# Cached keys stored with the head dimension on the partitions and loaded by whole pages, in a two-layer decoder step

## The chip, the cores and the metric

The kernel runs on one core of a Trainium2 chip. The metric is the device time of one launch in microseconds (us). Three runs of the kernel before took 2064.03, 2058.04 and 2050.94 us, so the median is 2058.04 us. The engines are named as the profile names them: PE is TensorE (PEld its weight loads), DVE is VectorE, ACT is ScalarE, POOL is GpSimd, SP is SyncE. SPq, ACTq and POOLq are the queues on which these engines issue transfers (DMAs).

## The reference, cut to what matters

One step of a decoder for a prompt of 256 tokens and 8 sequences of 8 new tokens each (64 sample tokens). Layer 0 is a gated linear attention, layer 1 a forgetting attention ("fox") with 8 heads of 128; each is followed by a mixture of 64 experts. The change touches only the sample part of the fox attention. Each of the 8 sequences has 1024 past tokens, kept in a cache of pages of 128 tokens, and a page table says which 8 pages are a sequence's:

```python
past = (cache_k[page_table].reshape(db, past_len, FOX_HEADS, FOX_HD),      # 8 x 1024 x 8 x 128 floats
        cache_v[page_table].reshape(db, past_len, FOX_HEADS, FOX_HD), ...)
s = jnp.einsum('bqhd,bkhd->bhqk', q[:, a:b], k[:, :nk]) * scale            # q: the 8 new tokens
s = s + fq[..., None] - fk[:, :, None, :]                                  # forget bias of query and key
p = jax.nn.softmax(jnp.where(mask, s, -jnp.inf), axis=-1)
outs.append(jnp.einsum('bhqk,bkhd->bqhd', p, v[:, :nk]))
```

All is float32. One sequence has 4.19 MB of cached keys and as many bytes of cached values, so the stage reads 67.1 MB from the cache.

## The kernel before

The program is written by hand for each engine, and the order of the work on an engine is the order of its code. Around the change it has these stages: the router and experts of layer 0; the product that makes keys and values of the new tokens (`kv`, four column blocks); the queries (`w_q`); the fox attention; its output product (`fox_wo`, two column blocks of 2.1 MB); the residual on DVE; the router and experts of layer 1.

Weights and pages share one buffer in SBUF, `ring`, of nine units of 8 KB on each partition. In the fox stage units 0 to 3 hold values and units 4 to 7 hold keys, one sequence in all, so there is no second buffer for either. A *group* is half of the heads (4 of 8) of one sequence: `GROUPS` is 16, group g is sequence `g // 2` and half `s = g % 2`. A page in the cache is 128 rows (tokens) of 8 heads x 128 floats, 4 KB a row. `load_pages` on SP takes, for one sequence, first the numbers of its eight pages out of SBUF into registers (`value_load`, L671), then the eight half pages of keys of half 0 (each 128 rows of 2 KB, 256 KB), the eight of values of half 0, the keys of half 1, and the values of half 1. A half page of keys waits until PE has turned the half page that lay there (`kt_full`), the values of a half wait until the values of the same half of the sequence before have been used (`fo_full`). All of it stands in one queue, so that what waits holds up what is behind it.

For one group PE transposes the eight half pages of keys, four heads each (`turn_keys`, L2551); ACT and DVE copy the result from PSUM to `kt_sb` in turn (`keys_turned`, L1341 and L1969); then PE makes the scores (`page_scores`, L2565), with the four heads side by side on the array, 32 columns each. DVE adds the forget bias and takes the maximum (`old_scores` for the first 512 keys, `new_scores` for the rest, L1999 to L2013), ACT takes the exponential (`exponents`, L1345), PE turns the probabilities (`turn_probs`, L2582), ACT copies them (`probs_turned`, L1351), and PE multiplies them with the values (`values`, L2597 and L2601). The softmax and the values of group g are done among the keys of group g + 1. One of the 16 parts of the prompt's attention (`prompt_scores`, `prompt_turn`, `prompt_values`) is done in each group as well.

The forget bias of the keys is fetched from DRAM by POOL in `fetch_bias`: for each group four DMAs, each of which writes one row of 1032 floats to eight partitions (32 KB). ACT fetches the gate and the router's weights at the start of the stage and the modulation of the experts at its end.

At the end of the stage `fox_wo` is loaded into the units of the keys. PE makes its first two products for the prompt rows, then the values of the last group, then the rest of the products; the residual on DVE (L1499) begins when the last group's output is turned (`turn_out`, L2609) and copied (L1987).

```python
for j in range(PAGES):                       # load_pages, for half 0 and then half 1
    if not first:
        sp.wait_ge(kt_full, b * 16 + (8 * half + j - 15))
    sp.dma_start(key_page(half, j), rows[:, half * 512:(half + 1) * 512])
...
sp.wait_ge(fo_full, b * 2 + (half - 1))      # then the eight half pages of values of that half
```

Of the kernel before, what the change touches and what calls it, by code (L numbers as in the profile page):

```python
# [8 lines left out]
ALU = mybir.AluOpType  # L9
ACT = mybir.ActivationFunctionType  # L10
AX = mybir.AxisListType.X
ds = bass.ds
# [164 lines left out]
def laid_out(inputs):  # L177
# [11 lines left out]
    arrays["exp_w"] = np.concatenate(halves, axis=-1)  # L189
    return arrays  # L190
# [8 lines left out]
def hybrid_trunk_step(nc, W, O):  # L199
# [18 lines left out]
    with ctx:  # L218
# [142 lines left out]
        kt_sb = carve(4 * 512, 4, 512)  # L361
# [22 lines left out]
        sc = ln_flat[:, 0:CTX]  # L384
        kv_rows = kt_sb
# [7 lines left out]
        def key_page(half, j):  # L393

            return ring_pair(4 + 2 * half)[:, j, :]
# [14 lines left out]
        for g in range(GROUPS):  # L410
            fox_pe += ["ps_full"] + ["ogT_full"] * (g >= 2) + ["pt_full"] * (3 * (g >= 1)) + ["p_turned", "po_full"]
            fox_act += ["exp_ready"] * (g >= 1) + ["p_exp_ready"] + ["pt_act"] * (2 * (g >= 1))
            fox_act += ["p_T_ready", "o_prompt_done"]
            fox_dve += ["p_max_ready"] + ["og_done"] * (g >= 2) + ["pt_dve"] * (g >= 1) + ["p_norm_ready", "sc_half"]
            fox_dve += ["og_ready"] * (g >= 1) + ["kn_ready"] * (g + 1 < GROUPS) + ["max_ready"]
        fox_pe += ["ogT_full"] + ["pt_full"] * 3 + ["ogT_full"]
        fox_act += ["exp_ready"] + ["pt_act"] * 2
        fox_dve += ["og_done", "pt_dve", "og_ready", "og_done"]
# [64 lines left out]
        kt_full, fo_full = sem("kt_full"), sem("fo_full")  # L483

        def plan():
# [35 lines left out]
            for half in range(2):  # L521
                wr.take(("fox_v", half), 2, (fo_full, GROUPS - 1 + half), loads=0)
            for half in range(2):
                wr.take(("fox_k", half), 2, (kt_full, 8 * GROUPS - 8 + 8 * half), loads=0)
# [79 lines left out]
        def _(sp):  # L604
# [64 lines left out]
            def load_pages(b, first=False):  # L669

                page = [sp.value_load(pages[0:1, ds(b * PAGES + j, 1)], min_val=0,  # L671
                                      max_val=W["cache_k"].shape[0] - 1) for j in range(PAGES)]
                for half in range(2):
                    if first:
                        free_units(("fox_k", half))
                    for j in range(PAGES):
                        if not first:
                            sp.wait_ge(kt_full, b * 16 + (8 * half + j - 15))
                        rows = W["cache_k"][ds(page[j], 1)].rearrange("o r h d -> (o r) (h d)")
                        sp.dma_start(key_page(half, j), rows[:, half * 512:(half + 1) * 512])\  # L680
                          .then_inc(sem(f"k_landed{half}{j}"), 16)
                    if first:
                        free_units(("fox_v", half))
                    else:
                        sp.wait_ge(fo_full, b * 2 + (half - 1))
                    for j in range(PAGES):
                        rows = W["cache_v"][ds(page[j], 1)].rearrange("o r h d -> (o r) (h d)")
                        sp.dma_start(ring_pair(2 * half)[:, j, :], rows[:, half * 512:(half + 1) * 512])\
                          .then_inc(sem(f"v_landed{half}"), 16)
# [22 lines left out]
            with sp.Fori(1, DB) as b:  # L712
                load_pages(b)
            for j in range(2):
                load_linear(("fox_wo", j), W["fox_w_o"], j)
# [234 lines left out]
        def _(act):  # L950
# [386 lines left out]
            def keys_turned(g, j):  # L1337
                act.wait_ge(kt_full, 8 * g + j + 1)
                if 8 * g + j >= 4:
# [1332 lines left out]
```

## Time and profile before

| what | us |
|---|---|
| runs, median (lowest to highest) | 2058.04 (2050.94 to 2064.03) |
| span of the profiled execution | 2061.4 |
| PE busy | 1673.2 (81%) |
| DVE busy | 686.2 (33%) |
| ACT busy | 310.8 (15%) |
| POOL busy | 354.5 (17%) |
| transposes of cached keys, PE L2551, 512 matmuls | 76.5 |
| copies of turned keys, DVE L1969 (64) and ACT L1341 (64) | 44.2 and 37.5 |

The profile is one execution, whose span is 3.4 us above the median of the runs. Busy time of PE is the time in which a matmul is under way; matmuls overlap. The chain that ended last is shared over the whole span, so it doesn't tell what binds a single stage; that is read from windows of time. All times below are counted from the start of the span.

### The profile page before, as it was taken

The numbers are of one execution on the slowest core, as the hardware profiler recorded it, in microseconds if no ns is written. First come the engines' busy times: TensorE is split into PE (matmuls) and PEld (weight loads), VectorE is DVE, ScalarE is ACT, GpSimd is POOL, SyncE is SP. The second block draws the span as 40 slices with busy tenths as digits, with TensorE's granted clock in tenths as the row PEclk, the third lists the DMA queues.
The fourth block names the chain that finished last, engine by engine and source line by source line (L and its number), as shares of the span: only waits on it lengthen the run. The fifth ranks groups of instructions, "written<-read, shape, count | busy, mean of one in ns | idle before, by whom it ended". The sixth has DMA issues, their size and how long they took to land. (4 is left out here: it accounts for less than half of the span.)

```text
span 2061.4 us, 33965 instructions
## 1 busy us (share of the span) xinstructions
PE 1673.2 (81%) x13033; PEld 1022.7 (50%) x13034; DVE 686.2 (33%) x1821; ACT 310.8 (15%) x665; POOL 354.5 (17%) x453
## 2 busy tenths in 40 slices
PE   5997988597788887775699998887687899887775
PEld 3455654354455554443355677664344455544432
DVE  0211235611413331221612265646412333331126
ACT  0121211111101111000001244331011011110110
POOL 3000100122212222221000222100122222222220
PEclk8998999699999999998789999998799999999997
DMA  9378882799999999994923599995599999999966
GB/s 330 145 289 324 312 333 97 300 421 422 424 383 388 417 420 407 402 393 161 361 67 139 186 289 341 317 352 217 211 424 424 409 420 404 422 418 410 409 261 229
DMA packets 132059, 674.12 MB, mean 327 GB/s; under 512 B 28111, under 2 KB 40527, under 8 KB 91620
## 3 DMA queue, kind: packets, MB, share of 16 engines
q1 hardware_dynamic: 84880, 570.20, 70.2%
q10 hardware_dynamic: 21604, 55.96, 8.1%
q0 software_dynamic: 25456, 46.27, 6.2%
q8 instruction: 87, 1.43, 0.3%
q14 instruction: 32, 0.26, 0.0%
HBM read 651.03 MB, written 46.94 MB: 339 GB/s over the span
## 5 line engine op out<-in xcount | busy, mean ns | idle before, releaser
L2346 PE MATMUL bank<-ring,work 128*64 128x256 f32 x4128 | 485.9, 388 | 109.7 <-DMA ring<-in_exp_w 107.2
L2346 PEld LDWEIGHTS bank<-ring,work 128*64 128x64 f32 x4128 | 328.3, 140 | 304.2 <-issue 120.3
L2358 PE MATMUL bank<-ring,work 128*64 128x512 f32 x1032 | 251.6, 605 | 63.6 <-DVE work L1782 60.4
L813 POOL DMA_INDIRECT work<-u_d,work x128 | 129.4, 1011 | 773.4 <-DVE work L1750 425.3
L2074 PE MATMUL bank<-ring,uT 128*128 128x512 f32 (+1 forms) x896 | 255.9, 501 | 6.7 <-DVE u L1499 4.2
L1750 DVE COPY work<-work 128x1 int32<-128x1 int32 (+1 forms) x128 | 19.3, 153 | 658.1 <-ACT work L1198 657.4
L2074 PEld LDWEIGHTS bank<-ring,uT 128*128 128x128 f32 (+1 forms) x896 | 118.5, 168 | 135.0 <-issue 113.8
L820 POOL DMA_INDIRECT pair_d<-work x128 | 133.1, 1040 | 114.2 <-issue 75.5
L2358 PEld LDWEIGHTS bank<-ring,work 128*64 128x64 f32 x1032 | 73.9, 136 | 151.4 <-issue 146.6
L1192 ACT COPY work<-bank 128x512 f32<-128x512 f32 x128 | 75.0, 586 | 368.0 <-PE bank L2358 367.9
L1198 ACT ACTIVATE work<-bank 128x128 f32<-128x128 f32 x128 | 35.5, 277 | 532.7 <-PE bank L2346 532.7
L2338 PE MATMUL bank<-ident,work 128*128 128x128 f32 x516 | 97.5, 312 | 15.0 <-DMA work<-u_d,work 15.0
L2338 PEld LDWEIGHTS bank<-ident,work 128*128 128x128 f32 x516 | 72.4, 209 | 65.5 <-issue 60.7
L2551 PE MATMUL bank<-ident,ring 128*128 128x128 f32 x512 | 76.5, 286 | 17.7 <-DMA ring<-in_cache_k 11.9
L1747 DVE COPY work<-bank 128x512 f32<-128x512 f32 x128 | 87.1, 680 | 1.3 <-PE bank L2338 1.3
L2096 PE MATMUL bank<-ring,cT 128*32 128x128 f32 x1792 | 62.0, 298 | 24.7 <-DMA ring<-in_ada_w 15.8
L2551 PEld LDWEIGHTS bank<-ident,ring 128*128 128x128 f32 x512 | 58.9, 145 | 30.4 <-DMA ring<-in_cache_k 21.0
L2096 PEld LDWEIGHTS bank<-ring,cT 128*32 128x32 f32 x1792 | 54.0, 121 | 33.4 <-DMA ring<-in_ada_w 17.4
L795 POOL DMA_DIRECT2D mod_d<-ada_out x24 | 16.9, 705 | 252.3 <-DVEq L1423 252.3
L1420 DVE TENSOR_TENSOR ada_out<-bank,ada_bias 128x128 f32<-128x128 f32 x28 | 8.2, 291 | 150.2 <-PE bank L2096 115.1
L2353 PE MATMUL bank<-ident,work 128*128 128x128 f32 x129 | 42.4, 329 | 18.8 <-DVE work L1780 9.4
L1782 DVE COPY work<-bank 128x128 f32<-128x128 f32 x128 | 37.3, 291 | 54.1 <-PE bank L2353 54.1
(361 smaller groups left out, 1696.9 us busy)
## 6 DMA issues: line engine op xcount, KB each, us to landing
ring<-in_exp_w SPq DMA_DIRECT2D x128, 2048.0 KB, 21.3
ring<-in_exp_w SPq DMA_DIRECT2D x128, 1024.0 KB, 20.8
ring<-in_ada_w SPq DMA_DIRECT2D x24, 2048.0 KB, 11.7
ring<-in_cache_k SPq DMA_DIRECT2D x128, 256.0 KB, 6.8
ring<-in_cache_v SPq DMA_DIRECT2D x128, 256.0 KB, 7.3
ring<-in_gla_w_in SPq DMA_DIRECT2D x6, 2048.0 KB, 17.0
ring<-in_kv_w_mod SPq DMA_DIRECT2D x4, 2048.0 KB, 11.8
work<-pair_d ACTq DMA_DIRECT2D x4, 2048.0 KB, 9.6
```

The costliest lines, as they stand in the source:

```text
L813: pool.indirect_dma_start(out=xg[:, s, :], out_offset=None, in_=u_d, in_offset=bass.IndirectOffsetOnAxis(ap=xi[:, s:s + 1], axis=0), bound ...
L820: pool.indirect_dma_start(out=pair_d, out_offset=bass.IndirectOffsetOnAxis(ap=yi[:, s:s + 1], axis=0), in_=y_sb[:, s, :], in_offset=None, ...
L1192: act.copy(y_sb[:, s, :], psum[3 + s][:, :]).then_inc(sem("y_ready"), 1)
L1747: dve.tensor_copy(xT[:, s, :], psum[3 + s][:, :]).then_inc(sem("xT_ready"), 1)
L1782: dve.tensor_copy(hT[:, s, :], psum[s][:, 2 * P:3 * P]).then_inc(sem("hT_ready"), 1)
L2074: ins = mm(out, uT[:, c, t0:t0 + r], ring_pair(unit)[:, c, cols], start=(c == 0), stop=(c == KT - 1), skip_group_check=(t == ST))
L2096: ins = mm(psum[adas.bank(n)][32 * i:32 * i + 32, 0:P], cT[:, c, :], ring_pair(unit)[:, c, i * P:(i + 1) * P], start=(c == 0), stop=(c == ...
L2338: ins = pe.transpose(psum[3 + s][:, j * P:(j + 1) * P], xg[:, s, j:512:4], ident[:, :])
L2346: ins = mm(psum[s][64 * c:64 * c + 64, 0:2 * P].rearrange("p (a n) -> p a n", a=2), xT[:, s, j * P + 64 * half:j * P + 64 * half + 64], gu ...
L2353: pe.transpose(psum[s][:, 2 * P:3 * P], hs[:, s, :], ident[:, :]).then_inc(event, 1)
L2358: ins = mm(psum[3 + s][64 * c:64 * c + 64, :], hT[:, s, 64 * f:64 * f + 64], w[:, f, c * 512:(c + 1) * 512], start=(f == 0), stop=(f == 1) ...
L2551: ins = pe.transpose(psum[j % 2][:, i * P:(i + 1) * P], key_page(s, j)[:, i * P:(i + 1) * P], ident[:, :])
```

## The change

The host writes the cached keys in another layout, `(page, head dimension, head, token)`, so that a page comes with the head dimension on the 128 partitions and 4 KB (8 heads x 128 tokens) on each. A page of values is also fetched whole, 4 KB on a partition. `turn_keys`, `keys_turned`, `kt_sb` and the semaphore `kt_full` are gone: `page_scores` uses a page as it lands, for both halves of the heads at once, into four PSUM banks. SP loads for a sequence eight whole pages of keys (512 KB each; page j waits until page j of the sequence before has been scored, `s_full`), then eight pages of values, of which the first waits until both halves of the sequence before have used their values (`fo_full`). For the last sequence `fox_wo` is loaded between its keys and its values. The loops on PE, DVE and ACT go over sequences instead of groups: the softmax of a sequence, for both halves, and its values follow its own keys and stand ahead of the keys of the next sequence. A second score buffer lies in unit 8 of `ring`, and a second buffer of turned probabilities in what was `kt_sb`.

```diff
+    arrays["cache_k"] = np.ascontiguousarray(inputs["cache_k"].transpose(0, 3, 2, 1)).reshape(-1, HD, FH * PAGE)
+    arrays["cache_v"] = np.ascontiguousarray(inputs["cache_v"]).reshape(-1, PAGE, FH * HD)
...
-                for half in range(2):
-                    for j in range(PAGES):
-                        if not first:
-                            sp.wait_ge(kt_full, b * 16 + (8 * half + j - 15))
-                        sp.dma_start(key_page(half, j), rows[:, half * 512:(half + 1) * 512])\
-                          .then_inc(sem(f"k_landed{half}{j}"), 16)
...
-                    else:
-                        sp.wait_ge(fo_full, b * 2 + (half - 1))
-                    for j in range(PAGES):
-                        sp.dma_start(ring_pair(2 * half)[:, j, :], rows[:, half * 512:(half + 1) * 512])\
-                          .then_inc(sem(f"v_landed{half}"), 16)
+                for j in range(PAGES):
+                    if not first:
+                        sp.wait_ge(s_full, b * PAGES + (j - PAGES + 1))
+                    sp.dma_start(key_page(j), W["cache_k"][ds(page[j], 1)].rearrange("o p n -> (o p) n"))\
+                      .then_inc(sem(f"k_landed{j}"), 16)
+                if last:
+                    for j in range(2):
+                        load_linear(("fox_wo", j), W["fox_w_o"], j)
+                for j in range(PAGES):
+                    elif not first and j == 0:
+                        sp.wait_ge(fo_full, b * 2)
+                    sp.dma_start(value_page(j), W["cache_v"][ds(page[j], 1)].rearrange("o p n -> (o p) n"))\
+                      .then_inc(sem(f"v_landed{j}"), 16)
...
+            def page_scores(b, j):
+                pe.wait_ge(sem(f"k_landed{j}"), 16 * (b + 1))
+                for s in range(2):
+                    for i in range(4):
+                        ins = mm(psum[2 * s + j // 4][32 * i:32 * i + 32, (j % 4) * P:(j % 4 + 1) * P], qz[:, s, i, :],
+                                 key_page(j)[:, (4 * s + i) * P:(4 * s + i + 1) * P], start=True, stop=True,
+                                 tile_position=(0, 32 * i), skip_group_check=True)
+                ins.then_inc(s_full, 1)
...
+            for b in range(DB - 1):
+                keys_of(b)
+                values(2 * b)
+                prompt_values(2 * b + 1)
+                values(2 * b + 1)
+            keys_of(DB - 1)
+            units = [weights_landed(pe, ("fox_wo", 0))]
+            pe.wait_ge(sem("sc_ready"), GROUPS)
             product(("fox_wo", 0, 0), 0, units[0])
-            turn_probs(GROUPS - 1)
+            prompt_values(GROUPS - 1)
             units.append(weights_landed(pe, ("fox_wo", 1)))
             product(("fox_wo", 1, 0), 0, units[1])
+            values(GROUPS - 2)
             values(GROUPS - 1)
```

The order of PE in the middle of the stage, before: rows of one group. L2551 turns keys, L2565 scores them, L2582 and L2587 turn the probabilities of the group before, L2533 belongs to the prompt, L2597 and L2601 are the values of the group before (a row's "x8" counts instructions).

```order
L2551 MATMUL bank<-ident,ring 128x128 x4
L2565 MATMUL bank<-work 32x128 x8
L2575 MATMUL bank<-work 32x8 x4
L2582 MATMUL bank<-ident,ln 128x128 x8
L2587 MATMUL bank<-ident,ln 8x128
L2551 MATMUL bank<-ident,ring 128x128 x8
L2565 MATMUL bank<-work 32x128 x8
L2533 MATMUL bank<-ln 128x128 x2
L2551 MATMUL bank<-ident,ring 128x128 x8
L2565 MATMUL bank<-work 32x128 x8
L2597 MATMUL bank<-ring,work 32x128 x32
L2601 MATMUL bank<-work 32x128 x4
```

The same place in the change: the end of one sequence's keys (L2560), then its own probabilities (L2579, L2586) and its own values (L2599, L2603); L2546, L2532 and L2538 belong to the prompt.

```order
L2560 MATMUL bank<-ring,work 32x128 x8
L2532 MATMUL bank<-work 128x256
L2579 MATMUL bank<-ident,ln 128x128 x8
L2579 MATMUL bank<-ident,ring 128x128 x8
L2586 MATMUL bank<-ident,ln 8x128
L2586 MATMUL bank<-ident,ring 8x128
L2538 MATMUL bank<-ln 128x128 x2
L2599 MATMUL bank<-ring,work 32x128 x32
L2603 MATMUL bank<-work 32x128 x4
L2546 MATMUL bank<-ln,work 128x128 x2
L2599 MATMUL bank<-ring,work 32x128 x32
L2603 MATMUL bank<-work 32x128 x4
```

The transposes of keys are gone, and between the last scores of a sequence and its values no keys of a later group stand any more.

The order of SP at the end of the stage, before: the last keys and values in the loop, then `fox_wo`, then the first experts of layer 1.

```order
L680 DMA ring<-in_cache_k 128x512
L688 DMA ring<-in_cache_v 128x512 x8
L712 REGISTER_ALU
L712 COMPARE_AND_BRANCH
L624 DMA ring<-in_fox_w_o 128x4096 x2
L640 DMA ring<-in_exp_w 128x4096
```

The same place in the change.

```order
L688 DMA ring<-in_cache_k 128x1024
L634 DMA ring<-in_fox_w_o 128x4096 x2
L698 DMA ring<-in_cache_v 128x1024 x8
L650 DMA ring<-in_exp_w 128x4096
L655 DMA ring<-in_exp_w 128x2048
```

`fox_wo` has moved ahead of the last values, which are now the last transfer that the attention waits for.

The order of PE at the end of the stage, before: the products of `fox_wo` are L2074, the last group's values L2597 and L2601, the turned output L2609.

```order
L2609 MATMUL bank<-ident,work 128x128
L2074 MATMUL bank<-ring,uT 128x512 x8
L2582 MATMUL bank<-ident,ln 128x128 x8
L2587 MATMUL bank<-ident,ln 8x128
L2074 MATMUL bank<-ring,uT 128x512 x8
L2597 MATMUL bank<-ring,work 32x128 x32
L2601 MATMUL bank<-work 32x128 x4
L2074 MATMUL bank<-ring,uT 128x512 x8
L2609 MATMUL bank<-ident,work 128x128
L2074 MATMUL bank<-ring,uT 128x512 x8
L2074 MATMUL bank<-ring,uT 64x256 x32
```

The same place in the change: the products are L2079, the values L2599 and L2603, the turned output L2611.

```order
L2079 MATMUL bank<-ring,uT 128x512 x8
L2546 MATMUL bank<-ln,work 128x128 x2
L2079 MATMUL bank<-ring,uT 128x512 x8
L2599 MATMUL bank<-ring,work 32x128 x32
L2603 MATMUL bank<-work 32x128 x4
L2599 MATMUL bank<-ring,work 32x128 x32
L2603 MATMUL bank<-work 32x128 x4
L2079 MATMUL bank<-ring,uT 128x512 x8
L2611 MATMUL bank<-ident,work 128x128 x2
L2079 MATMUL bank<-ring,uT 128x512 x8
L2079 MATMUL bank<-ring,uT 64x256 x32
```

Two groups' values stand there instead of one, and no probabilities are turned between the first two products.

## Rows read from the trace of the kernel before

**Rows 1.** Windows: busy us (count) by engine, clock, DMA share, GB/s.

```profile
1600.00:1640.00 40.00, 32.30 (x206) 18.28 (x207) 13.27 (x37) 3.45 (x8) 10.28 (x10) 1.00 1.01 423
1225.00:1287.00 62.00, 54.31 (x895) 43.40 (x888) 37.02 (x97) 25.04 (x55) 12.97 (x25) 0.97 1.05 342
1168.00:1372.00 204.00, 179.44 (x2922) 145.01 (x2925) 125.02 (x324) 87.24 (x189) 36.30 (x70) 0.97 0.99 315
```

**Rows 2.** Transfers, 1225 to 1287 us: GB/s in 40 slices of 1.55 us.

```profile
GB/s 350 389 389 386 367 383 222 226 295 383 390 385 383 366 302 244 208 385 387 395 369 375 312 249 193 369 366 350 391 385 371 385 262 261 286 391 387 385 371 369
```

**Rows 3.** Transfers issued from 1168 to 1372 us: count, KB each, us to landing.

```profile
ring<-in_cache_v SPq DMA_DIRECT2D x120, 256.0 KB, 7.5
ring<-in_cache_k SPq DMA_DIRECT2D x112, 256.0 KB, 7.2
ring<-in_fox_w_o SPq DMA_DIRECT2D x2, 2048.0 KB, 12.9
mscale<-bias_d POOLq DMA_DIRECT2D x28, 32.2 KB, 6.1
mshift<-bias_d POOLq DMA_DIRECT2D x28, 32.2 KB, 6.3
```

**Rows 4.** Transfers from 1371 to 1381 us, when `fox_wo` and experts are loaded.

```profile
DMA packets 545, 4.28 MB, mean 428 GB/s; under 512 B 57, under 2 KB 57, under 8 KB 316
```

**Rows 5.** SP's issues in order of time: start, us, count.

```profile
1168.10 4.22 SPq L688 DMA_DIRECT2D ring<-in_cache_v  x8
...
1226.58 3.65 SPq L688 DMA_DIRECT2D ring<-in_cache_v  x8
1236.03 4.44 SPq L680 DMA_DIRECT2D ring<-in_cache_k  x8
...
1360.46 4.49 SPq L688 DMA_DIRECT2D ring<-in_cache_v  x8
1365.16 7.09 SPq L624 DMA_DIRECT2D ring<-in_fox_w_o  x2
```

**Rows 6.** Groups of instructions: busy us, mean ns, then idle time before them.

```profile
L2551 PE MATMUL bank<-ident,ring 128*128 128x128 f32 x512 | 76.5, 286 | 17.7 <-DMA ring<-in_cache_k 11.9 <-DVE work L1969 3.4 <-ACT work L1341 1.2
L1969 DVE COPY work<-bank 128x512 f32<-128x512 f32 x64 | 44.2, 690 | 15.0 <-PE bank L2551 13.8
```

**Rows 7.** PE in order of time: scores, values, and four transposes at either clock.

```profile
1244.35 0.63 PE L2551 MATMUL bank<-ident,ring 128*128 128x128 f32 x4
...
1249.91 0.64 PE L2565 MATMUL bank<-work 128*32 128x128 f32 x16
...
1252.31 0.42 PE L2601 MATMUL bank<-work 8*32 8x128 f32 x8
...
1257.88 1.06 PE L2551 MATMUL bank<-ident,ring 128*128 128x128 f32 x4
```

**Rows 8.** One group from its last scores to its values, in order of time.

```profile
1241.52 0.75 DVE L2008 SCALAR_TENSOR_TENSOR ln<-bank,work,mshift 128x512 f32<-128x512 f32 x1 [0.57 <-PE bank L2565]
...
1243.18 2.28 POOL L923 DMA_DIRECT2D mshift<-bias_d  x4 [1.81 <-DVE ln L2009]
1243.30 0.16 DVE L2013 TENSOR_TENSOR stat<-stat 128x1 f32<-128x1 f32 x1
...
1244.73 1.16 ACT L1345 ACTIVATE ln<-ln,stat 128x1032 f32<-128x1032 f32 x1
...
1246.73 1.07 ACT L1351 COPY work<-bank 128x512 f32<-128x512 f32 x2 [0.36 <-PE bank L2582]
...
1250.37 2.02 PE L2597 MATMUL bank<-ring,work 128*32 128x128 f32 x64
```

**Rows 9.** The end of the stage, in order of time.

```profile
1378.88 8.83 PE L2074 MATMUL bank<-ring,uT 128*128 128x512 f32 x16 [1.59 <-DMA ring<-in_fox_w_o]
...
1397.73 7.13 PE L2074 MATMUL bank<-ring,uT 128*128 128x512 f32 x16
...
1405.12 1.27 DVE L1499 SCALAR_TENSOR_TENSOR u<-mgate,bank 128x512 f32<-128x512 f32 x2
```

More of the change, by code:

```diff
@@ L711, in _ @@
             load_pages(0, True)
-            with sp.Fori(1, DB) as b:
+            with sp.Fori(1, DB - 1) as b:
                 load_pages(b)
-            for j in range(2):
-                load_linear(("fox_wo", j), W["fox_w_o"], j)
+            load_pages(DB - 1, last=True)
             load_experts(1)
@@ L2038, in _ @@
+            out_turned(DB - 1)
             residual(2, "fox_wo", 4)
@@ L2578, in turn_probs, with new_scores @@
+            def new_scores(b):
+                if b:
+                    wait(pe, "og_done", b)
+                for s in range(2):
+                    for i in range(4):
+                        mm(psum[7][32 * i:32 * i + 32, s * DT:(s + 1) * DT], qz[:, s, i, :], kn[:, s, i, :],
+                           start=True, stop=True, tile_position=(0, 32 * i), skip_group_check=True)
             def turn_probs(g):
@@ L2638, in _, with turn_out, keys_of @@
-            turn_out(GROUPS - 2)
-            units = [weights_landed(pe, ("fox_wo", j)) for j in range(1)]
-            wait(pe, "o_prompt_done", GROUPS)
+            def turn_out(b):
+                wait(pe, "og_ready", 2 * b + 2)
+                for s in range(2):
+                    ins = pe.transpose(psum[7][:, (1 + 2 * s) * P:(2 + 2 * s) * P], og[:, s, :], ident[:, :])
+                ins.then_inc(signal("ogT_full"), 1)
+            def keys_of(b):
+                page_scores(b, 0)
+                prompt_scores(2 * b)
+                page_scores(b, 1)
+                if b:
+                    turn_out(b - 1)
+                page_scores(b, 2)
+                page_scores(b, 3)
+                prompt_turn(2 * b)
+                page_scores(b, 4)
+                new_scores(b)
+                page_scores(b, 5)
+                page_scores(b, 6)
+                prompt_values(2 * b)
+                page_scores(b, 7)
+                prompt_scores(2 * b + 1)
+                turn_probs(2 * b)
+                turn_probs(2 * b + 1)
+                turn_new_probs(b)
+                prompt_turn(2 * b + 1)
```

301 lines of the change are left out of this document (127 added, 174 removed).

## The prediction

> **What bounds the kernel now.** I read first the windows, to find what is full in the fox stage. From 1168 to 1372 us PE is busy 179.4 of 204 us, and the transfer engines are busy for 0.99 of it while they move only 315 GB/s [rows 1]. Beside it stands a window of experts, whose loads are runs of 8 and 16 KB: just as full, and 423 GB/s. So the stage is full of transfers that go slowly, and PE, though it looks busy, is second: its transposes of keys sat idle before them 17.7 us in all, most of it for the keys to land [rows 6].
>
> Then the strip of transfers in a steady stretch, to see why they go slowly [rows 2]. There are two things in it. On the plateaus the rate is 385 to 391 GB/s, call it 388: that is what half pages with runs of 2 KB reach. And there are four dips to about 200 to 300 GB/s, each some 5 us wide. They follow the fetches of the forget bias: POOL issues four from 1243.18 to 1245.46 us [rows 8], and slices 14 to 17 of the strip (1245 to 1251 us) are low. Mean 342 GB/s over 62 us is 21.2 MB, which at 388 would take 54.6 us; 7.4 us are lost in four dips, 1.85 us for the four fetches of a group.
>
> Last, SP's issues [rows 5]. Once per sequence it stops between values and keys for 5.8 us (1230.23 to 1236.03 us) while it takes the page numbers out of SBUF, with at most the 2.1 MB of half a sequence's values under way, which is 5.4 us at 388. So the queue runs about dry there, which is why the whole window moves 315 and the steady stretch 342.
>
> **The change, part by part.** Time runs from 1168.10 us, when SP issues the second half of the first values [rows 5]. That point stays: in both kernels it waits for the last query product. By then 6.3 MB lie in the ring in both (before: keys, values, keys of a half each; after: all first keys and four pages of values).
>
> *Transposes and copies.* 512 transposes (76.5 us of PE) and 64 copies on DVE (44.2 us, [rows 6]) and as many on ACT go. I cost this at nothing by itself, since the transfers hide it; it decides only whether PE can follow. For one sequence PE is left with 8 pages of scores of 0.64 us, which is what 16 matmuls take [rows 7]; two sets of values of 2.02 + 0.42 [rows 7, 8]; and turned probabilities and the prompt's two parts, about 6 us. That is 16 us.
>
> *Bytes and runs.* After 1168 us the stage still has to load 232 half pages, 60.8 MB [rows 3]; gate and router weights, 1.0 MB by their shapes; the modulation, 1.6 MB, which now comes ahead of the last values; and 56 bias fetches, 1.8 MB with the new values. That is 65.2 MB, and `fox_wo` with 4.2 MB. No row shows a stream of 4 KB runs. The bounds are 388 (2 KB, [rows 2]) and 428 GB/s (8 and 16 KB, [rows 4]). These are 2.58 and 2.34 us per MB. If a run costs a constant beside a part per byte, the time of 1 MB is c + a / (length in KB); with 2 KB for the one and some 12 KB for the other, a is 0.58 and c 2.29, and at 4 KB that is 2.44 us per MB: 410 GB/s. I take 410, and keep 388 and 428 for the range. So: 65.2 / 0.410 = 159.0 us, plus 4.2 / 0.428 = 9.8 us.
>
> The Trainium skill (DMA: Bandwidth & Descriptors, "Why small descriptors are slow") gives a fixed overhead of about 3 cycles for a packet of 32-byte beats. By that a 2 KB run loses 3 of 67 cycles and a 4 KB run 3 of 131, an estimate of 397 GB/s instead of 410, and the sum would be 5 us longer. The rows show a larger step from 2 KB to 8 and 16 KB (10%) than the page allows (4%), so I stay with the rows.
>
> *Bias fetches.* Their number and size don't change, only the places. I keep 1.85 us for each of the 14 groups that are left: 25.9 us. The bounds are 0 (they fall where the queue has slack) and twice that.
>
> *SP's pause.* It stays, but stands behind eight whole pages of values, 4.2 MB or 10.2 us of transfers. It is costed at nothing, covered by these; without the cover it is 5.8 us a sequence. I add 3 us for the start of the queue and for the first wait of values on the first sequence.
>
> Sum: 159.0 + 9.8 + 25.9 + 3 = 197.7, so the last page of the last values lands at 1366 us.
>
> *The new wait.* Values of sequence b + 1 now wait until both halves of b have been used, and behind them in SP's queue stand the keys of b + 2. Is that ever late? After the last page of keys of b has landed: 0.64 for its scores; DVE 1.94 for each half (1241.52 to 1243.46 in [rows 8]), then the exponential, turning and copies, which took 1244.73 to 1247.80 for one half and take some 4.5 for two; with the rest about 9.5 us to the first values. The values of b need 10.2 + 1.85 = 12 us to land, so they are still the later; 0.7 us after the last page the first half is done, 0.75 later its bank is free, and 2.4 us later the second: done about 16.5 us after the keys, where the next values must be issued 23 us after them. Slack 6 us. The cycle of PE alone (scores and prompt 7.5, softmax 9, values 5.6) is 22 us against 25 of the transfers (8.4 MB and fetches at 410, and 3.7).
>
> *The end.* Before, the second half of `fox_wo` was issued at 1372 us [rows 5] and landed some 13 us later [rows 3], at 1385; then came a product, the last values, a product, and the residual at 1405.12 [rows 9], 20 us behind the last landing. After, the first two products are made while the last values load. Behind the landing stand 0.7 (last page of values), 0.75, 2.4 (second half), one product of 7.1 [rows 9], 0.6 for turning and copying: 11.6 us. The residual starts at 1378, 27 us earlier. Of these about 9 are the rate, 9 SP's pauses, 9 the end.
>
> What follows (residual, router, experts of layer 1) is unchanged and moves with it: the first experts' weights need 18.9 MB, 45 us at 423 GB/s at most, and have 55 us until the experts start. So 2061.4 - 27 = 2034 in the profiled execution, and 2058.0 - 27 = 2031 against the median; I say 2032.
>
> **The rivals.** (1) As worked out, 2032, by itself 2022 to 2042: chance 0.58. (2) *PE's cycle binds.* PE will wait more often, and after waits it ran at the lower of its two clocks (1.2 instead of 2.4 GHz): four transposes took 1.06 us instead of 0.63, while the windows' mean was 0.97 [rows 1, 7]. If scores, softmax and values take 28 us a sequence, six sequences cost 18 us more, of which the end gives some back: about 2045. For it: softmax and values no longer have another group's keys beside them. Against: scores are hardly longer at that clock. Chance 0.19. (3) *4 KB runs go no faster than 2 KB:* 65.2 MB at 388 is 168.0, +9 us: 2041. Chance 0.10. (4) *The dips vanish,* because the fetches fall elsewhere; then PE's 22 us bind: 3 us a sequence less, 2012. Chance 0.08. (5) *Slower: one buffer for a whole sequence.* If keys landed to both halves' values done takes more than 23 us instead of 16.5, the values' wait empties the queue, and each further us costs 7 us. At 33 us it is 70 us later, of which 27 are the gain: 2100. It would take softmax times twice those of [rows 8]; chance 0.05. The Trainium skill (Trainium Kernel Development and Optimization, Best Practices) asks for double buffers to overlap transfers with work; the halves before came nearer to that, and this rival is what that rule would do here.
>
> **The numbers.** The forecast is the likeliest case, 2032. The range 2012 to 2056 leaves out the tails of (2) and (4) and all of (5). A measurement can tell about 1% from no change, here 20.6 us, so faster means below 2037. Of (1) 0.8 lies there (0.46), of (4) all, of (2) and (3) a third: together 0.63. Slower is (5): 0.05. The rest is 0.32.
>
> **What would show it.** Right: a strip of the stage with plateaus near 410 GB/s; no pause of the queue behind values; the transfers busy for all of the stage while PE falls to about 65%; the residual's first row 25 to 30 us earlier. Wrong: plateaus at 388 (case 3); slices of little transfer with SP waiting for the values (cases 2 and 5); dips gone (case 4); or a first product of `fox_wo` that starts late, since its weights now go ahead of the values only if the last keys were scored in time.

## The result, and the profile after

The change made the kernel a little faster: 20 runs of each on the same chips gave a median of 2045.66 us (2031.96 to 2052.30) against 2056.24 us (2043.56 to 2069.09). The ratio is 0.9942 with a 95% interval of 0.9924 to 0.9960, so 8 to 16 us are saved, 11.9 by the ratio. I had said 26. The time lies in the range; the size of the gain does not hold.

The profiled execution has a span of 2042.3 us, 19.1 less than that of before. Not all of this is the change's: the stage itself began 10 us earlier, in work that the change does not touch. So I compare stages, from the end of the last query product on PE to the first row of the residual on DVE. Here are that product in before, the same product in after, and the residual in after (start us, us, engine, line, operation).

```profile
1140.27 27.80 PE L2513 MATMUL bank<-uT,ring 128*128 128x320 f32 x96
```

```profile
1130.25 27.80 PE L2518 MATMUL bank<-uT,ring 128*128 128x320 f32 x96
...
1384.88 1.27 DVE L1503 SCALAR_TENSOR_TENSOR u<-mgate,bank 128x512 f32<-128x512 f32 x2
```

The stage took 1405.12 - 1168.07 = 237.05 us before ([rows 9] has its end) and 1384.88 - 1158.05 = 226.83 us after: 10.2 us less, which agrees with the runs. Kernels below that share the program up to some point differ by 2 or 3 us there (the last scores begin 183.2 us into the stage in after, 182.3 in scale_late, 185.8 in mod_late), so differences of a stage time below 3 us tell nothing.

The windows of after: a steady stretch that answers to the second of [rows 1], then the stage in three parts (busy us and count by engine, clock, DMA share, GB/s).

```profile
1215.00:1277.00 62.00, 44.06 (x731) 33.29 (x731) 27.36 (x85) 19.06 (x43) 12.46 (x24) 0.80 1.03 349
1158.00:1194.00 36.00, 26.42 (x480) 19.80 (x480) 19.36 (x57) 10.89 (x25) 7.13 (x14) 0.79 0.90 308
1194.00:1316.00 122.00, 91.38 (x1605) 68.09 (x1605) 52.34 (x162) 32.30 (x77) 24.00 (x47) 0.82 1.02 344
1316.00:1372.00 56.00, 43.30 (x469) 27.56 (x472) 16.62 (x48) 14.21 (x30) 5.19 (x10) 0.79 0.91 323
```

PE is busy for 71% of the steady stretch where it was for 88%, at a granted clock of 0.80 in place of 0.97; the transfers are as full as before. The strip of the same stretch, which answers to [rows 2] (GB/s in slices of 1.55 us):

```profile
GB/s 402 410 412 288 212 275 412 399 415 407 346 254 212 325 410 396 412 415 402 315 254 217 410 396 407 415 397 267 235 247 382 402 402 410 415 407 318 230 230 415
```

The plateaus stand at 400 to 415 GB/s instead of 388, and the dips are all still there, as deep as before. SP's issues, which answer to [rows 5] (start, us, count):

```profile
1166.24 4.32 SPq L688 DMA_DIRECT2D ring<-in_cache_k  x8
1183.89 4.05 SPq L698 DMA_DIRECT2D ring<-in_cache_v  x8
1193.92 4.54 SPq L688 DMA_DIRECT2D ring<-in_cache_k  x8
...
1316.00 6.65 SPq L688 DMA_DIRECT2D ring<-in_cache_k  x8
1335.53 7.16 SPq L634 DMA_DIRECT2D ring<-in_fox_w_o  x2
1342.81 4.95 SPq L698 DMA_DIRECT2D ring<-in_cache_v  x8
```

From the keys of the second-next sequence (1193.92) to those of the last (1316.00) five sequences pass: 24.4 us each. I had said 25. So the middle of the stage went as forecast, and most of the missing gain is at its two ends. The last stretch on PE: the last values, the product and the turned output.

```profile
1366.86 1.56 PE L2599 MATMUL bank<-ring,work 128*32 128x128 f32 x48
1370.35 0.43 PE L2599 MATMUL bank<-ring,work 128*32 128x128 f32 x8 [1.93 <-DMA ring<-in_cache_v]
1371.57 0.43 PE L2599 MATMUL bank<-ring,work 128*32 128x128 f32 x8 [0.79 <-DMA ring<-in_cache_v]
...
1373.26 3.61 PE L2599 MATMUL bank<-ring,work 128*32 128x128 f32 x64 [0.92 <-DVE work L1984]
...
1377.15 7.13 PE L2079 MATMUL bank<-ring,uT 128*128 128x512 f32 x16
```

The last page of the last values landed at 1371.5, 213.5 us into the stage; by the sum it should have been 198.

**Where the 15.5 us are.** The three windows moved 36 x 308 + 122 x 344 + 56 x 323 = 71.15 MB. At 410 GB/s that is 173.5 us; the other 40.0 of the 213.5 us were lost. The forecast had 69.4 MB, 168.8 us with its two rates, and 28.9 us lost (3 for the start, 25.9 in dips). By windows, with two groups' fetches in the first, ten in the second and two in the third:

| part of the stage | lost, forecast (us) | lost, after (us) |
|---|---|---|
| start, 1158 to 1194 | 3 + 3.7 = 6.7 | 36 - 11.09 MB / 0.41 = 8.9 |
| middle, 1194 to 1316 | 18.5 | 122 - 41.97 / 0.41 = 19.6 |
| end, 1316 to 1371.5 | 3.7 | 55.5 - 18.09 / 0.41 = 11.4 |
| bytes more than forecast | 0 | 1.75 MB / 0.41 = 4.3 |

So about 8 us are lost at the end, 4 are bytes that the sum did not hold (1.0 MB of them the norm's weights), and 2 are lost at the start. The strip of the end, 1345 to 1371 us (slices of 0.65 us), shows the first of these: the queue holds `fox_wo` and the last values, and yet the rate falls to 250 to 300 GB/s again and again, with no bias fetch near.

```profile
GB/s 403 403 429 429 416 403 334 391 384 359 397 353 366 271 284 296 290 246 258 403 410 416 334 258 258 290 296 233 277 391 403 410 403 403 321 214 246 208 145 88
```

### The profile page after: what moved, and what is told of

The parts are those of the page before. It is cut to its first block and busy times, and to the rows that moved or that the text cites. A ratio compares the mean times of both kernels' runs of the same rounds, so it can differ in the third digit from the quotient of the medians.

```text
span 2042.3 us, 32181 instructions
## 1 busy us (share of the span) xinstructions
PE 1641.2 (80%) x12521; PEld 988.0 (48%) x12522; DVE 647.0 (32%) x1757; ACT 277.1 (14%) x601; POOL 354.5 (17%) x453
## 5 line engine op out<-in xcount | busy, mean ns | idle before, releaser
L2079 PE MATMUL bank<-ring,uT 128*128 128x512 f32 (+1 forms) x896 | 258.1, 508 | 5.9 <-DVE u L1503 4.5
L2079 PEld LDWEIGHTS bank<-ring,uT 128*128 128x128 f32 (+1 forms) x896 | 119.8, 171 | 134.9 <-issue 116.5
L2101 PEld LDWEIGHTS bank<-ring,cT 128*32 128x32 f32 x1792 | 53.4, 119 | 24.4 <-DMA ring<-in_kv_w_mod 9.3
L2560 PE MATMUL bank<-ring,work 128*32 128x128 f32 x1024 | 44.0, 298 | 18.2 <-DMA ring<-in_cache_k 13.1
L1784 DVE TENSOR_TENSOR work<-work,bank 128x128 f32<-128x128 f32 x128 | 35.6, 278 | 33.5 <-ACT work L1207 33.2
## 6 DMA issues: line engine op xcount, KB each, us to landing
ring<-in_gla_w_in SPq DMA_DIRECT2D x6, 2048.0 KB, 17.7
```

The lines of the kernel that those rows point to most:

```text
L2079: ins = mm(out, uT[:, c, t0:t0 + r], ring_pair(unit)[:, c, cols], start=(c == 0), stop=(c == KT - 1), skip_group_check=(t == ST))
L2101: ins = mm(psum[adas.bank(n)][32 * i:32 * i + 32, 0:P], cT[:, c, :], ring_pair(unit)[:, c, i * P:(i + 1) * P], start=(c == 0), stop=(c == ...
L2560: ins = mm(psum[2 * s + j // 4][32 * i:32 * i + 32, (j % 4) * P:(j % 4 + 1) * P], qz[:, s, i, :], key_page(j)[:, (4 * s + i) * P:(4 * s + ...
```

## The experiments

Theory after the result: the stage is bound by its transfers at the rate and with the dips that I read; the missing gain is in the loads that ACT issues beside the last values, and in the wait of `fox_wo` for the last keys. The rival: the order of PE, now a chain of scores, softmax and values for each sequence, binds, and the full transfers only wait along. And the dips, still 26 us, had no cause yet.

All results in one table. The ratios of a row are to runs of the kernel before on the same chip; the stage is that of the profiled execution.

| kernel | stage (us) | median (us) | ratio to before (95%) |
|---|---|---|---|
| before | 237.1 | 2056.24 | 1 |
| after | 226.8 | 2045.66 | 0.9942 (0.9924 to 0.9960) |
| runs2k | 234.1 | 2054.35 | 0.9975 (0.9948 to 1.0002) |
| wo_last | 233.1 | 2050.05 | 0.9961 (0.9936 to 0.9986) |
| mod_late | 232.0 | 2053.33 | 0.9967 (0.9941 to 0.9994) |
| scale_late | 219.5 | 2039.09 | 0.9892 (0.9858 to 0.9927) |
| rows8 | 228.1 | 2047.14 | 0.9947 (0.9920 to 0.9975) |
| bias_act | 228.3 | 2043.30 | 0.9916 (0.9888 to 0.9945) |
| bias_once | 200.5 | 2026.28 | 0.9853 (0.9811 to 0.9895) |
| bias_spread | 209.2 | 2032.01 | 0.9873 (0.9828 to 0.9917) |
| tok4 | 209.5 | 2031.11 | 0.9868 (0.9836 to 0.9900) |
| tok4_late | 203.5 | 2024.01 | 0.9839 (0.9809 to 0.9868) |
| before_tok4 | 230.5 | 2056.40 | 0.9982 (0.9965 to 0.9999) |

**Runs of 2 KB in the changed kernel (runs2k).** The host stores a page as two half pages, and one transfer reads both:

```diff
-    arrays["cache_k"] = np.ascontiguousarray(...).reshape(-1, HD, FH * PAGE)
+    arrays["cache_k"] = np.ascontiguousarray(np.ascontiguousarray(...).reshape(-1, HD, FH * PAGE).reshape(-1, P, 2, 512).transpose(0, 2, 1, 3))
-                    sp.dma_start(key_page(j), W["cache_k"][ds(page[j], 1)].rearrange("o p n -> (o p) n"))\
+                    sp.dma_start(key_page(j).rearrange("p (a n) -> p a n", a=2),
+                                 W["cache_k"][ds(page[j], 1)].rearrange("o a p n -> p (o a) n"))\
```

and the same for the values.

> The changed kernel with the pages stored in DRAM as two half pages, so that a page is still one transfer of 512 KB but comes in runs of 2 KB instead of 4 KB. Theory (run length alone sets the plateau, 388 GB/s against 410): 60.8 MB take 8.4 us longer, plateaus near 388, stage 235 us, about 2054 us. Rival (the runs cost the same time when the transfer is large): plateaus at 410, stage within 3 us of 226.8.

The stage took 234.1 us, 7.2 more than after, and its plateaus are those of before (strip of 1225 to 1287 us):

```profile
GB/s 387 306 250 206 381 387 389 382 391 291 222 238 359 383 386 389 387 385 307 162 230 346 389 385 386 390 352 209 226 297 383 400 370 389 386 319 238 234 246 392
```

So the run length alone carries the rate, and it is worth about what the sum said (8.4). By the runs, more than half of the change's gain is gone with it.

**The place of the output product's weights (wo_last).** The two loads of `fox_wo` stand behind the last values again:

```diff
-                if last:
-                    for j in range(2):
-                        load_linear(("fox_wo", j), W["fox_w_o"], j)
                 for j in range(PAGES):
                     ... the eight pages of values
+                if last:
+                    for j in range(2):
+                        load_linear(("fox_wo", j), W["fox_w_o"], j)
```

> The changed kernel with one part undone: the weights of the output product are loaded behind the last values, as in the kernel before, not ahead of them; the order on PE stays. By the prediction's sum the place of these weights was worth 9 us, so the stage would take 236 us. Theory now: the last values wait until 1332.5 us for those of the sequence before, and the weights until 1335.5 us for the last keys, so the two orders wait nearly alike; the last values no longer come last, but two products, the values and one product stand behind the weights: 2 to 5 us longer, 229 to 232 us. Rival: the weights wait for the last keys with nothing else in the queue, and the values fill that hole now: 3 to 5 us shorter.

It cost 6.3 us, between the 9 of the prediction and the 2 to 5 of the theory; the rival, that it would be shorter, is out. PE stands idle for the weights before its first product, as its row shows:

```profile
1363.29 9.12 PE L2079 MATMUL bank<-ring,uT 128*128 128x512 f32 x16 [8.22 <-DMA ring<-in_fox_w_o]
```

In this kernel the last values were issued 177.4 us into the stage, in after the first half of `fox_wo` at 177.5. Whichever stands first has to wait, the values for the values of the sequence before, the weights for the last keys, and the queue runs low for the same time. The gap is not the order's doing. That it comes of having one buffer for a sequence is argued from these waits; no run gave the pages a second buffer.

**ACT's loads beside the last values (mod_late, scale_late).** In after ACT issues the modulation's scale and shift (1.6 MB) between the last exponentials and the copies of the turned probabilities, and the norm's weights (1.0 MB) at 1360 us. mod_late moves both behind the last values, scale_late the scale and shift alone:

```diff
                 exponents(2 * b + 1)
-                if b == DB - 1:
-                    load_modulation(4, 1, "m")
                 probs_turned(2 * b)
...
             wait(act, "pt_full", 5 * DB)
             load_norm(1, 0)            # in mod_late: below, with the modulation
+            act.wait_ge(fo_full, GROUPS - 1)
+            load_modulation(4, 1, "m")
```

> The changed kernel with ACT's loads of the modulation and of the norm's weights (2.6 MB) moved behind the last values, where before they were issued beside them. Theory: without them the last values land some 8 us earlier, near 1363 us, but PE makes the two first output products until 1366.9 us, so the values follow these, and the residual begins 3 to 5 us earlier: stage 222 to 224 us. Rival 1 (the landing of the values alone binds): 8 to 11 us earlier. Rival 2 (the modulation, now late, is waited for behind the residual): the residual earlier, but the run as a whole no faster or slower.

> The changed kernel with only the modulation's scale and shift (1.6 MB) moved behind the last values; the norm's weights, for which the residual waits, stay where they were. Theory: the last values land some 6 us earlier, PE's first two products still end at the same time, so the residual begins 4 to 5 us earlier (222 to 223 us), and scale and shift are there when DVE wants them, 4 us behind the residual's start: about 2041 us. Rival (they come too late, since the first experts' weights join them in the queue): residual earlier, the run as a whole as before.

mod_late took 5.2 us more, and rival 2 held in a form that I had not seen: the residual itself waits for the norm's weights, because their landing is counted on the semaphore of the gate. PE shows both halves of it, and DVE the wait between them:

```profile
1372.04 1.95 PE L2599 MATMUL bank<-ring,work 128*32 128x128 f32 x64
...
1384.43 0.38 PE L2611 MATMUL bank<-ident,work 128*128 128x128 f32 x2
1394.89 1.29 DVE L1503 SCALAR_TENSOR_TENSOR u<-mgate,bank 128x512 f32<-128x512 f32 x2 [9.62 <-DMA ln<-in_ln_b]
1395.63 13.51 PE L2079 MATMUL bank<-ring,uT 128*128 128x512 f32 x48 [10.82 <-DVE u L1503]
```

Its query product ended at 1162.85 us. The values ran without a wait, right behind the products, and the output was turned 221.6 us into the stage where after needed 226.1, but then PE stood for 10.8 us. Without ACT's loads the transfers held 386 to 443 GB/s from 1357 us until the queue ran out, and the last values landed 205.3 us into the stage, 8 earlier than in after.

scale_late keeps the norm's weights in place, and there the gain is: 219.5 us, 7.3 less than after, where I had said 4 to 5. The last page of the last values was issued and landed thus, first in after, then in scale_late (start us of the issue; us from it to landing):

```profile
L698 SPq DMA_DIRECT2D ring<-in_cache_v x1: 449/449/449, 1347.3 to 1347.3; - x1
DMA to landing us min/median/max: 24.2/24.2/24.2
```

```profile
L698 SPq DMA_DIRECT2D ring<-in_cache_v x1: 393/393/393, 1349.5 to 1349.5; - x1
DMA to landing us min/median/max: 14.3/14.3/14.3
```

From the issue of `fox_wo` (1335.53, 1338.60 and 1343.11 us) to this landing it is 36.0 us in after, 25.2 in scale_late and 25.0 in mod_late (where the page is issued at 1354.6 and lands 13.5 us later). So scale and shift, 1.6 MB or 3.9 us at 410 GB/s, put the landing off by some 11 us. The norm's weights add nothing that these traces show: ACT issues them at 1360.1 us, and they fall beside the values in after only because these are late by then. All 2.6 MB would be 6.4 us; the rest are the slow slices. The rows of scale_late's end:

```profile
1360.89 7.03 PE L2079 MATMUL bank<-ring,uT 128*128 128x512 f32 x16
1367.85 1.96 PE L2599 MATMUL bank<-ring,work 128*32 128x128 f32 x64
...
1371.03 1.95 PE L2599 MATMUL bank<-ring,work 128*32 128x128 f32 x64 [0.87 <-DVE work L1984]
```

Beside the wait for values (1.93 + 0.79 in after) and the second half at the lower clock (3.61 us at a granted clock of 0.52 in after, 1.95 here), there is a third part: in after the four issues themselves hold ACT, 0.34 + 0.64 + 0.45 + 0.61 = 2.0 us, partly ahead of the copies for which PE waits. Of these 2.0 us 1.2 reach PE, as its wait for the copies shows, first in after, then in scale_late:

```profile
1349.35 1.94 PE L2579 MATMUL bank<-ident,ring 128*128 128x128 f32 x8 [1.68 <-ACT work L1357]
```

```profile
1350.64 1.94 PE L2579 MATMUL bank<-ident,ring 128*128 128x128 f32 x8 [0.44 <-ACT work L1357]
```

ACT's issues in after, from the second on:

```profile
1346.69 0.64 ACTq L975 DMA_DIRECT2D mscale<-mod_d  x1
1347.31 0.19 ACT L1349 ACTIVATION_READ_ACCUMULATOR ring<-ring,stat 128x1 f32 x1
1347.42 0.45 ACTq L974 DMA_DIRECT2D mshift<-mod_d  x1
1347.91 0.61 ACTq L975 DMA_DIRECT2D mshift<-mod_d  x1
1348.62 1.07 ACT L1357 COPY work<-bank 128x512 f32<-128x512 f32 x2 [1.12 <-PE bank L2579]
```

**What the dips cost, and whether PE binds behind them (bias_once).** The bias is fetched for the first sequence alone, and DVE waits for that alone:

```diff
                     pool.wait_ge(sem("sc_ready"), b * 2 + (s - 1))
-                    fetch_bias(b, s)
...
-                dve.wait_ge(sem(f"bias_fetched{s}"), 64 * (b + 1))
+                dve.wait_ge(sem(f"bias_fetched{s}"), 64)
```

> The changed kernel without the fetches of the forget bias after the first sequence (the other sequences use the first one's bias; 56 transfers of 33 KB are left out). It prices all dips at once. Theory: each group's four fetches cost 1.85 us, 26 us in all, but PE's own cycle of 22 to 23 us a sequence binds when they are gone, so the stage loses 2 to 3 us a sequence and some 3 us at its end: 205 to 212 us instead of 226.8, about 2028 us. Rival 1 (the cycle of PE and the softmax binds already, and the full transfers only wait along): 224 to 227 us. Rival 2 (transfers alone bind): 201 us.

200.5 us: rival 2, the transfers alone. The 26.3 us saved are 14 groups at 1.88 us. The bytes of the 56 fetches, 1.85 MB or 4.5 us at 410 GB/s, are in this, and the prediction counted them apart; so the dips by themselves cost 21.8 us, 1.56 a group, where it had read 1.85 from the strip of before. The strip of 1215 to 1277 us has no dip left:

```profile
GB/s 402 357 375 328 378 415 400 416 399 404 396 404 407 412 407 412 404 410 407 410 407 357 404 370 412 404 407 399 404 404 415 410 418 396 357 394 390 390 412 407
DMA packets 6910, 24.65 MB, mean 398 GB/s; under 512 B 892, under 2 KB 892, under 8 KB 6901
```

The keys are issued every 20.9 us here, so PE's cycle is below that; the 22 us that I gave it were too many, and the chain on PE binds nowhere in the sequences of the changed kernel, which take 24.4.

**What makes the dips (rows8, bias_act, bias_spread).** A fetch writes one row of the bias, 4 KB, eight times, from POOL's queue, to eight adjacent partitions. Each kernel changes one of the three; rows8 and bias_spread thereby leave out the right bias for most sample tokens, so they price the transfers alone:

```diff
 rows8
-                    pool.dma_start(key_bias[s][32 * i:32 * i + DT, :], row.to_broadcast([DT, CTX]))
+                    rows = bias_d[ds((s * 4 + i) * DB + b - (7 if s * 4 + i else 0), DT), :]
+                    pool.dma_start(key_bias[s][32 * i:32 * i + DT, :], rows)
 bias_act (on ACT, behind its last step of sequence b)
+                if b < DB - 1:
+                    for s in range(2):
+                        fetch_bias(b + 1, s)      # act.dma_start of the same rows to the same partitions
 bias_spread
-                    pool.dma_start(key_bias[s][32 * i:32 * i + DT, :], row.to_broadcast([DT, CTX]))
+                    pool.dma_start(key_bias[s][i:32:4, :], row.to_broadcast([DT, CTX]))
```

> One part of the changed kernel is altered: a fetch of the forget bias reads eight different rows of the bias in DRAM, where before it read one row eight times. Bytes, packets and places stay; the forget bias of most sample tokens is another row's. Theory (the dips of the transfers come from eight packets that read the same row at once): the dips go, the transfers run at 410 GB/s throughout, a sequence takes 22 to 23 us instead of 25.4, and the stage from the last query product to the residual takes 10 to 20 us less than the 226.8 us of the changed kernel; about 2030 us. Rival (it is the software queue, the small packets, or the writing to eight partitions): dips as before, stage within 3 us of 226.8.

> The changed kernel with the bias fetches of the second to the eighth sequence issued by ACT on its hardware queue, behind its last step of a sequence, instead of by POOL; same rows, same partitions. Theory (where the packets go makes the dips, not who issues them): dips of the same depth, all eight fetches of a sequence in one place, stage 224 to 229 us. Rival (the software queue makes them): no dips, stage 205 to 215 us.

> The changed kernel with one number of the bias fetches altered: the eight rows of a fetch go to partitions four apart (0, 4, ... 28) in place of eight adjacent ones; the sample tokens get a wrong bias. Packets, bytes, queue and source stay. Theory (eight packets at once to adjacent partitions crowd one entrance of SBUF, and the page's packets to it stand behind them): the slices of 200 to 300 GB/s go, and the stage comes near that without the fetches, 205 to 215 us. Rival (the software queue itself, whatever it writes): dips as before, 225 to 229 us.

Strips of 1215 to 1277 us, first rows8, where my theory fell:

```profile
GB/s 410 399 420 299 265 212 394 412 404 407 400 311 259 218 369 410 412 402 410 415 304 259 204 412 407 396 418 328 193 265 243 394 389 399 415 415 407 307 214 249
```

bias_act, where the dips of a sequence lie together and are as deep:

```profile
GB/s 410 415 404 407 415 407 300 237 209 282 205 365 407 410 412 407 407 412 410 399 412 399 299 206 201 214 208 260 394 412 412 410 404 415 412 399 418 415 304 246
```

and bias_spread, where they are nearly gone:

```profile
GB/s 365 386 418 391 423 407 363 407 412 399 415 407 415 352 384 386 412 410 407 399 402 407 397 407 402 418 410 304 413 312 418 415 402 418 379 376 410 415 415 410
```

So it is neither the source nor the queue; it is that eight writes go at once to eight adjacent partitions, and the whole stream falls to 200 to 300 GB/s with them. Sending them four partitions apart won 17.7 of the 26.3 us. The Trainium skill (SBUF — State Buffer, "Door 1: The DMA port swizzle") says that transfers enter SBUF by 16 ports and that four neighbouring partitions share one; by that, eight adjacent partitions reach two ports and eight that are four apart reach eight. The runs agree: the dips all but go. They tried no other spacing, so that it is the ports, and not the distance itself, rests on the page. That other transfers stall with them fits a second page of the Trainium skill (DMA: Bandwidth & Descriptors, "Back-pressure in remote DMA"), which tells it of another kind of transfer: a full port holds up the engines behind it.

**The bias put right for good (tok4, tok4_late, before_tok4).** The eight tokens of a head get the partitions 0, 4, ... 28 of its 32, wherever the layout is used:

```diff
-                triangle(causal8[32 * i:32 * i + 32, :], ALU.is_ge, 0, [[-1, DT]], 1, NEG)
+                triangle(causal8[32 * i:32 * i + 32, :], ALU.is_ge, 0, [[-4, DT]], 1, NEG)
-                    pool.dma_start(fqc[32 * i:32 * i + DT, s::2],
+                    pool.dma_start(fqc[32 * i:32 * i + 32:4, s::2],
-                    pool.dma_start(key_bias[s][32 * i:32 * i + DT, :], row.to_broadcast([DT, CTX]))\
+                    pool.dma_start(key_bias[s][32 * i:32 * i + 32:4, :], row.to_broadcast([DT, CTX]))\
-                    run.do(dve.tensor_copy(qz[:, s, :, 0:DT], ...))
+                    run.do(dve.tensor_copy(qz[:, s, :, 0:32:4], ...))
-                                          .rearrange("p (i n) -> p i n", i=4)[:, :, 0:DT])
+                                          .rearrange("p (i n) -> p i n", i=4)[:, :, 0:32:4])
```

tok4 is after with this, tok4_late scale_late with this, before_tok4 the kernel before with this.

> The changed kernel with the eight sample tokens of a head on partitions four apart (0, 4, ... 28 of its 32) instead of adjacent, everywhere that the layout is used: queries, forget bias, mask and output. Nothing is left out. Theory (the dips come from eight packets to adjacent partitions): as with the bias spread before, stage 207 to 212 us, about 2032 us. Rival (the spread helped because all heads' rows fell into partitions 0 to 31, or because the bias was wrong): stage 220 to 229 us.

> The kernel before this one, with the modulation's scale and shift moved behind the last values too. Theory (the two gains lie in different places, the dips within the sequences and the loads beside the last values): they add up, stage 201 to 206 us, about 2025 us. Rival (with the dips gone the last values land before PE has made its two products anyway): stage as without the move, 207 to 212 us.

> The kernel before the change, with the eight sample tokens of a head on partitions four apart, nothing else. It shows how much of the dips' 26 us the old order could have had. Theory (transfers at 388 GB/s bind there, PE is second with 179 of 204 us busy): the dips go and PE binds for part of it: stage 215 to 224 us instead of 237. Rival 1 (transfers alone bind): 211 us. Rival 2 (PE and its copies bind): 232 us or more.

tok4 has a stage of 209.5 us, tok4_late of 203.5: the gains add up, as they lie in different places. tok4_late is the fastest kernel here, 0.9839 of before, some 33 us.

before_tok4 missed all three expectations. Its stage is only 6.6 us shorter than that of before. Its middle (1194 to 1316 us, columns as above), and SP's issues for one sequence:

```profile
1194.00:1316.00 122.00, 109.54 (x1905) 89.40 (x1893) 76.69 (x200) 52.41 (x116) 23.74 (x46) 1.00 0.97 337
```

```profile
1235.60 4.91 SPq L680 DMA_DIRECT2D ring<-in_cache_k  x8
1240.70 4.82 SPq L688 DMA_DIRECT2D ring<-in_cache_v  x8
1245.76 5.73 SPq L680 DMA_DIRECT2D ring<-in_cache_k  x8
1251.63 4.32 SPq L688 DMA_DIRECT2D ring<-in_cache_v  x8
1261.74 4.71 SPq L680 DMA_DIRECT2D ring<-in_cache_k  x8
```

PE is busy for 90% at its full clock and the transfers go at 337 GB/s with 388 to be had: a sequence takes about 26 us. Two things can hold it there, and no run separates them. One is PE with its transposes. The other is SP: its four rows of issues take 19.8 us and its pause for the page numbers 5.8, which together are nearly the sequence, and the rate falls to 253 GB/s from 1260 to 1270 us, around the end of a pause. The change takes away both the transposes and half of SP's issues, so the gain of tok4 over before_tok4 cannot be put down to the transposes alone.

## Why the prediction was half right

**The bound: right.** Transfers bound the stage before and bind it after; bias_once, which takes transfers away and nothing else, gave back their whole time. What I read too wide was the margin: before_tok4 shows that something else, PE or SP's issues, stood close behind.

**4 KB runs at 410 GB/s, worth 8.4 us: right.** Plateaus at 400 to 415, and 7.2 us when the runs are halved.

**Bias dips, 1.85 us for each of 14 groups: they stayed, as the sum had it, but the size agrees in part by luck.** The sum held 25.9 us for the dips and 4.5 for the bytes of the fetches; bias_once gave back 26.3 for both. Two of the four dips from which I read 1.85 (from 1234 and from 1259 us in [rows 2]) lie also at pauses of SP, and without dips the stream runs at 398 GB/s in the mean, not at the 410 of its plateaus, which goes the other way. The cause of the dips was not asked for.

**Values that wait for a whole sequence: no loss in the middle, as said,** but not with the 6 us to spare that I gave it. SP issued the last values of the loop up to 11 us after it had issued the keys, when 4.2 MB of keys, 10.2 us, were all that covered it. Rival 5 did not come, by a narrow margin.

**SP's pause, costed at nothing: right.** No slices of the strip of after are low behind the values. But the reason that I gave for 315 GB/s over the whole stage of before against 342 in the steady stretch was wrong: that stretch holds two pauses itself, and the slow part lies elsewhere, nearly half of it in the first 26 us, which moved 245 GB/s.

**Rival 2, PE at the lower clock: half of it came.** The clock fell to 0.80 in the steady stretch, but nothing waited for PE there; it cost 1.7 us once, in the second half of the last values.

**The step that failed is "Bytes and runs", with "The end" that rests on it.** I counted 1.6 MB of modulation that "now comes ahead of the last values" at 410 GB/s, 3.9 us. By scale_late this load put off the last values by some 11 us, and its issues put off PE's first product by 1.2. In these 11 us are the slow slices beside it and 1.0 MB of norm's weights, which I had left out and which ran beside the values once these were late. I also gave `fox_wo` 9.8 us at 428 GB/s and no wait, where it stands behind the last keys, and while it did, the queue ran low: in the table the end lost 7.7 us more than the dips, of which some 2.5 fall between 1330 and 1345 us, with SP waiting from 1322.65 to 1335.53, and 5 beside ACT's loads. The order was worth 6.3 us (wo_last) of the 9 that I gave it.

**The start: 2 us more than the 3.** The second values waited until 1183.89 for the first sequence to be done, and from 1181.4 to 1185.9 us the transfers fell to between 48 and 228 GB/s. A smaller term still, the tail behind the last page, was 13.3 us for 11.6. With the 15.5 us at the landing these make the 17 us between the forecast of 27 for the profiled execution and the 10.2 of its stage.

Why the loads of the modulation run slowly beside the pages is not settled: two thirds of their bytes go to all 128 partitions and the rest to 64, so the cause of the bias dips does not plainly explain them. No run tried another source or another shape for them.

## What to carry to other kernels

A transfer that binds is bound by its whole queue's surroundings: before pricing a faster stream, list every transfer of every engine in the window, those of the end too, price each by a measured row and not by its bytes, and count the issues on an engine that stands in the path. A small fetch can cost far more than its bytes: 33 KB written to eight adjacent partitions cost a 410 GB/s stream half a microsecond, and spreading the rows four partitions apart took most of that back at no cost. And relieving the second bound pays more when the first is relieved too: the new layout by itself was worth 10 us, and 21 us (before_tok4 against tok4) once the dips were gone.

## What the hardware showed that I had not expected

- Four fetches of 33 KB to eight adjacent partitions each cost the stream 1.88 us (bias_once against after, 14 groups), of which their own bytes are 0.32 at 410 GB/s. With rows four partitions apart the same fetches cost some 0.6 us (bias_spread: 8.7 us of 14 groups left).
- It made no difference beyond 3 us of the stage whether the eight writes of a fetch read one row or eight (rows8), or whether POOL's or ACT's queue carried them (bias_act).
- Loads of rows that are copied to 128 or 64 partitions beside a stream of pages took some 11 us of its time (scale_late against after), where the 1.6 MB that were moved are 3.9 us and all 2.6 MB 6.4.
- The granted clock was 0.80 in the steady stretch of after, where PE was busy for 71%, and 1.00 in before_tok4 at 90%. The busy share alone does not order them: rows8 had 0.85 at 68% in the stretch of after.
